# Two-layer streaming encoder on 8 cores: seven prompt cores and a sample core, four-tile fp32 products for the light rows

### Which function is being tuned?

```python
mod = silu(c) @ w_ada[i] + b_ada[i]            # (2048, 6144) per layer; one c for each group
shift, scale, gate = split(mod, 3)
h = rmsnorm(x, g_norm[i]) * (1 + scale) + shift
# layer 0
z = h @ w_in                                   # q, K, V 1024 each; cq, ckv 512 each; kpe 64; gate 2048
o_a = diff_attention(q, K, V)                  # 8 heads, softmax - lam * softmax, chunk-causal
o_b = mla_attention(q_lat, q_pe, ckv, kpe)     # 8 heads over a 512-wide latent
x = x + gate * ((cat(o_a, o_b) * silu(zgate)) @ w_out)      # w_out (2048, 2048)
# layer 1
u, g = split(h @ w_in_pool, 2)                 # (2048, 4096)
d = trailing_means(u) - u                      # windows 2, 4, 8, 16, over 15 rows of state
x = x + gate * (((d @ w_grp) * scale_pool * silu(g)) @ w_out_pool)
y = rmsnorm(x, g_final)                        # also returned: new K, V, ckv, kpe and pool rows
```

### Which lines change?

Cores 0 to 6 each take 74 prompt rows and a halo of 15 (M = 89) over all 512 prompt rows (R = 512). Core 7 takes the sample: the same program, with the cached keys, values and latents brought in by DMA and added to the computed ones, so that a softmax spans NK = 544 keys on each core. There is one `c` per core, so GpSimd sums nothing.
K, V, C, P and three quarters of the gate rows are still split (65 units). The `ada` products, q, cq, the first quarter of the gate, and the products out, u, pg, grp and pout use raw float32 weights. They run in rounds of four matmuls with 32-row stationary tiles at the four column tiles of the array: three tiles of rows for one chunk of 512 columns, and one tile of the fourth chunk. Attention has 16 softmaxes instead of 22; the maximum of each map gets an instruction of its own. Weight slots are 13, later 28 as memory comes free. There are 439 weight units.

```diff
-OWN = NP // CORES
-HALO = 16
-NQ = HALO + OWN
-M = NS + NQ
-R = NS + NP
+PROMPT_CORES = CORES - 1
+OWN = -(-NP // PROMPT_CORES)
+HALO = 15
+M = HALO + OWN
+R = 512
+EXTRA = 32
+NK = R + EXTRA
-SLOTS = 8
-MORE_SLOTS = 4
+SLOTS = 13
+LATER_SLOTS = {"latents": 2, "splits": 4, "keys": 9}
+TILES = 4
+TW = P // TILES
+BLOCKS = -(-M // TW)
-SPLIT_KINDS = ("ada", "K", "V", "C", "P", "q", "cq", "gate", "out", "u", "pg", "grp", "pout")
+SPLIT_KINDS = ("K", "V", "C", "P", "gate")
...
+    def rounds(kind):
+        n_k = PARTS[kind] // 2
+        even = n_k - STAGGER[kind]
+        own = [(k, c) for k in range(even) for c in range(3)] + [(k, c) for c in range(3) for k in range(even, n_k)]
+        fourth = [(k, b) for k in range(n_k) for b in range(BLOCKS)]
+        return [lambda o=o, f=f: round_(kind, *o, *f) for o, f in zip(own, fourth)]
...
# TensorE, "ada"
-                        halves = ((cond4, wh), (cond4, wl)) if s.split is not None else ((cond0, wr),)
-                        for n, (cv, w) in enumerate(halves):
-                            m = mm(PS[0:4, s.bank, :], cv[:, k, :], w[:, kk * COL:(kk + 1) * COL],
-                                   k == 0 and n == 0, k == KT - 1 and n == len(halves) - 1)
+                        for half in range(2):
+                            tile = slice(TW * (2 * kk + half), TW * (2 * kk + half + 1))
+                            m = mm(PS[tile, s.bank, 0:AW], cond32[:, 2 * s.part + kk, :],
+                                   wr[:, kk * COL + half * AW:kk * COL + (half + 1) * AW], s.first, s.last)
# TensorE, "round"
+                    tasks = [(3, s.fourth[0], s.fourth[1], BLOCKS, s.fourth[1])]
+                    tasks += [(s.own[1], s.own[0], b, b, s.own[1]) for b in range(BLOCKS)]
+                    for chunk, k, b, tile, bank in tasks:
+                        t = PLAN.column_unit[s.what, k, chunk // 2]
+                        rows = slice(TW * b, min(TW * b + TW, M))
+                        at = 4 * chunk + k if s.what == "grp" else k
+                        dst = PS[TW * tile:TW * tile + rows.stop - rows.start, COLUMN_BANKS[s.what][bank], :]
+                        m = mm(dst, by_rows[s.what][:, at, rows], place_of(t.slot)[:, chunk % 2 * COL:(chunk % 2 + 1) * COL], k == 0, k == n_k - 1)
# TensorE, wide products
-                        for n, (w, h) in enumerate(((wh, h_hi), (wh, h_lo), (wl, h_hi))):
-                            for a in range(2):
-                                m = mm(PS[0:width, b + a, 0:HALF], w[:, ws], h[:, k, a * HALF:(a + 1) * HALF], ...)
+                            for n, (w, h) in enumerate(((wh, h_hi), (wh, h_lo), (wl, h_hi))):
+                                m = mm(PS[0:width, s.bank + e, :], w[:, at:at + width], h[:, k, :], k == 0 and n == 0, k == KT - 1 and n == 2)
# VectorE, maxima of the differential maps
-                        mine.after(dve.tensor_reduce(t[:, 0:2], PS[0:NQ, f.pair:f.pair + 2, :], AX.X, ALU.max))
-                        dve.tensor_scalar(t[:, 2:4], t[:, 0:2], -scale, None, ALU.mult).then_inc(maxed, 1)
+                        for e in range(2):
+                            mine.after(dve.tensor_reduce(t[:, e:e + 1], PS[0:M, 2 * e:2 * e + 2, 0:HALF], AX.XY, ALU.max))
+                            dve.tensor_scalar(t[:, 2 + e:3 + e], t[:, e:e + 1], -DIFF_SCALE, None, ALU.mult).then_inc(maxed, 1)
# GpSimd: the sums for the second c are gone
-                            pool.tensor_tensor(into, into, w, ALU.add).then_inc(ada_summed[1], 1)
# second norm, behind layer 0: h1 in one VectorE instruction for each 128 columns, no high and low parts
+                    for q in range(4):
+                        k = 4 * s.j + q
+                        ins = dve.tensor_scalar(h1[:, k], PS[:, s.lane, q * M:(q + 1) * M], aff[:, 1, k:k + 1], mod[:, 2, k:k + 1],
+                                                ALU.mult, ALU.add)
# last norm: x * gfin is formed as each chunk of x lands, and only the scale by 1/rms comes after the norm, on VectorE and ScalarE
+                        dve.tensor_tensor(gfin_b[:, cs], x[:, cs], gfin_b[:, cs], ALU.mult).then_inc(x_final, 1)
```

More of the change, by code:

```diff
@@ L11 @@
+import collections
 from contextlib import ExitStack
@@ L130, in add, with more_slots, next_row, unit @@
         return s
[L132 to L136, removed]
+    def more_slots(name):
+        first, count = n.slots, LATER_SLOTS[name]
+        n.slots += count
+        n.fresh.append((n.unit + first, range(first, first + count)))
+        slots_from.update({slot: name for slot in range(first, first + count)})
+    def next_row(kind):
+        bank = n.row_banks[n.row % len(n.row_banks)]
+        n.row += 1
+        n.row_turns[bank] += 1
+        return bank, n.row_turns[bank] - 1
+    def unit(kind, chunk, part=0):
+        split = kind in SPLIT_KINDS
+        while n.fresh and n.fresh[0][0] <= n.unit:
+            n.ring.extendleft(n.fresh.popleft()[1])
+        slot = n.ring.popleft()
+        n.ring.append(slot)
         s = add(kind, chunk=chunk, part=part, unit=n.unit, slot=slot, turn=n.slot_turns[slot],
@@ L145, in unit @@
             s.high = s.split % HIGH
[L146 to L152, removed]
+        if kind == "vada":
+            s.nth = n.vada
+            n.vada += s.last
+            n.vdone += 1
+            s.vdone = n.vdone
+            return s
+        if kind in COLUMN_KINDS:
+            return s
+        n.done += 1
         s.done = n.done
-        if kind in ("out", "pout"):
-            s.bank = OUT_BANKS[chunk]
         if kind in WIDE_KINDS:
@@ L178, in lane, with row, round_ @@
         return s
+    def row(kind, **kw):
+        s = add(kind, **kw)
+        s.bank, s.row_turn = next_row(kind)
+        return s
     def chunk_units(kind, chunk):
         return [lambda p=p: unit(kind, chunk, p) for p in range(PARTS[kind])]
+    def round_(kind, k, c, fourth_k, fourth_b):
+        for key in ((kind, k, c // 2), (kind, fourth_k, 1)):
+            if key not in found.column_unit:
+                part = len([u for u in found.column_unit if u[0] == kind])
+                s = unit(kind, key[2], part)
+                s.k = key[1]
+                found.column_unit[key] = s
+        n.done += 1
+        s = add("round", what=kind)
+        s.own, s.fourth = (k, c), (fourth_k, fourth_b)
+        s.first = kind not in found.bank_turns
+        if s.first:
+            found.bank_turns[kind] = {b: n.row_turns[b] for b in COLUMN_BANKS[kind] if b in ROW_BANKS}
+        n_k = PARTS[kind] // 2
+        if c == 1:
+            found.column_unit[kind, k, 0].done = n.done
+        if c == 2:
+            found.column_unit[kind, k, 1].done = n.done
+        if k == n_k - 1:
+            found.column_done[kind, c] = n.done
+        if (fourth_k, fourth_b) == (n_k - 1, BLOCKS - 1):
+            found.column_done[kind, 3] = n.done
@@ L209, in build_schedule, with take @@
-    early = {(3, 3): ("K", 0), (3, 6): ("K", 1)}
-    for j, a in enumerate(SHIFT0):
+        s.what = made.kind
+        found.expand[made.kind, nth] = s
+        return s
+    def take(items, count):
+        for _ in range(count):
+            if items:
+                items.pop()()
+    late = [*SHIFT1, *SCALE1, *GATE0, *GATE1]
+    chunks = [chunk_units("ada", a) for a in late[:FIRST]]
+    by_vector = []
+    for n_a, a in enumerate(late[FIRST:]):
+        items = chunk_units("vada", a)
+        items[5:5] = [lambda n_a=n_a: expand(late[n_a + FIRST - 1])]
+        by_vector += items
@@ L211, in build_schedule @@
+    by_vector.reverse()
+    for j in range(4):
+        for p in range(8):
+            unit("ada", SCALE0[j], p)
+            if j == 0:
+                add("square", k=2 * p)
+                add("square", k=2 * p + 1)
+            if j and p == 2:
+                expand(SHIFT0[j - 1])
+                add("h", j=j - 1)
+        if j == 0:
+            add("rstd")
         for p in range(8):
-            unit("ada", a, p, plain=p % PLAIN_SHIFT == PLAIN_SHIFT - 1)
+            unit("ada", SHIFT0[j], p)
@@ L213, in build_schedule @@
             if p == 2:
[L214 to L220, removed]
+                expand(SCALE0[j])
+                add("h_scale", j=j)
+            if j and p in (1, 4, 7):
+                unit("K", p // 3, j - 1)
+    for n_c in range(FIRST):
+        for n_g, go in enumerate(chunks[n_c]):
+            go()
+            if n_c == 0 and n_g == 2:
+                expand(SHIFT0[3])
+                add("h", j=3)
@@ L223, in turn_later @@
+    for i in range(3):
+        unit("K", i, 3)
+    if FIRST == 2:
+        expand(late[0])
+    n.row, n.row_banks = 0, ROW_BANKS
     def turn_later(kind, chunk):
@@ L260, in build_schedule, with rows_out_later, go @@
-    light_even, vector_even = len(light) / (len(heavy) - 1), VECTOR_EARLY / (len(heavy) - 1)
-    light_owed, vector_owed = 0.0, 0.0
+    light = rounds("rows")
+    turns = []
+    def rows_out_later(chunk):
+        def go():
+            kind, j = ROWS[chunk]
```

(135 more changed lines are left out.)

1597 lines of the change are left out of this document (690 added, 907 removed).

### What did one profiled run look like?

One profiled execution on the slowest core, in us unless ns is written; L12 is line 12 of the kernel. 1 busy time (PEld: TensorE's weight loads), 2 busy tenths in 40 slices (PEclk: granted clock), 3 DMA queues, 4 the chain that ended last, 5 costly groups with the idle time before them and its releaser, 6 DMA issues.

```text
span 1115.0 us, 16645 instructions; the slowest of 8 cores (1097.8 to 1115.0 us)
## 1 busy us (share of the span) xinstructions
PE 924.8 (83%) x4894; PEld 699.9 (63%) x4894; DVE 840.2 (75%) x920; ACT 586.2 (53%) x881; POOL 409.7 (37%) x296
## 2 busy tenths in 40 slices
PE   4679899889699788989883996779677796999995
PEld 0122269778698688978862875635455664677664
DVE  2386966797867879779679789596877776888786
ACT  3374564555545545454344266254335374777774
POOL 2000004655444636465367479474446200000000
PEclk9889999999889979999995586679898897999998
DMA  8989964757556447666565484553455689899993
GB/s 253 343 268 285 320 212 152 253 194 257 187 186 242 163 159 245 208 231 221 172 192 157 145 284 154 185 160 123 131 183 173 206 277 282 274 328 337 330 333 133
DMA packets 68356, 249.17 MB, mean 223 GB/s; under 512 B 8383, under 2 KB 8448, under 8 KB 67375
## 3 DMA queue, kind: packets, MB, share of 16 engines
q1 hardware_dynamic: 66620, 242.46, 65.7%
q0 software_dynamic: 1648, 5.65, 1.9%
HBM read 245.74 MB, written 2.34 MB: 222 GB/s over the span
## 4 chain that ended last, share of the span: by engine, by line
PE 39%; DVE 25%; DMA 14%; issue 13%; ACT 6%; DVEq 1%; SPq 1%; POOL 0%; ACTq 0%; POOLq 0%
PE banks L818 38%; DMA w_raw<-in_weights 14%; DVE acc L1401 11%; DVE w_lo L1387 5%; ACT w_hi L1165 3%; ACT w_scaled L1150 1%; DVE acc L1398 1%; DVE h_lo L1467 1%; DVE st L1533 1%; DVE pd L1547 0%; SPq L739 0%; DVE xT L1459 0%; DVE ckv_p L1496 0%; DVE st L1536 0%; PE banks L830 0%
## 5 line engine op out<-in xcount | busy, mean ns | idle before, releaser
L1387 DVE TENSOR_TENSOR w_lo<-w_raw,w_hi 128x1024 fp32r<-128x1024 f32 x273 | 359.2, 1339 | 155.5 <-ACT w_hi L1165 153.7
L765 POOL TENSOR_TENSOR acc<-acc,w_scaled 128x512 f32<-128x512 f32 x240 | 377.4, 1572 | 238.4 <-ACT w_scaled L1150 210.8
L1165 ACT ACTIVATE w_hi<-w_raw 128x1024 fp32r<-128x1024 f32 x273 | 283.8, 1054 | 181.9 <-DMA w_raw<-in_weights 131.5
L1401 DVE SCALAR_TENSOR_TENSOR acc<-w_raw,cond,acc 128x512 f32<-128x512 f32 x240 | 297.3, 1239 | 19.7 <-DVE mod L1411 1.5
L1150 ACT ACTIVATE w_scaled<-w_raw,cond 128x512 f32<-128x512 f32 x256 | 169.4, 714 | 84.7 <-DMA w_raw<-in_weights 56.3
L818 PE MATMUL banks<-h_hi,w_hi 128*128 128x272 f32 (+1 forms) x672 | 148.7, 304 | 29.7 <-DVE w_lo L1387 29.7
L818 PE MATMUL banks<-h_lo,w_hi 128*128 128x272 f32 (+1 forms) x672 | 145.1, 299 | 0.0
L818 PE MATMUL banks<-h_hi,w_lo 128*128 128x272 f32 (+1 forms) x672 | 144.1, 297 | 0.0
L818 PEld LDWEIGHTS banks<-h_hi,w_hi 128*128 128x128 f32 (+1 forms) x672 | 111.5, 198 | 40.3 <-issue 39.0
L818 PEld LDWEIGHTS banks<-h_lo,w_hi 128*128 128x128 f32 (+1 forms) x672 | 111.6, 198 | 0.0
L818 PEld LDWEIGHTS banks<-h_hi,w_lo 128*128 128x128 f32 (+1 forms) x672 | 110.3, 196 | 0.0
(11 more groups left out here) (291 smaller groups left out, 1193.1 us busy)
## 6 DMA issues: line engine op xcount, KB each, us to landing
w_raw<-in_weights SPq DMA_DIRECT2D x452, 512.0 KB, 5.6
xT<-in_xT SPq DMA_DIRECT2D x4, 1088.0 KB, 15.5
x<-in_x_rows POOLq DMA_DIRECT2D x1, 896.0 KB, 8.2
scale_b<-in_scale_pool POOLq DMA_DIRECT2D x1, 896.0 KB, 13.7
gfin_b<-in_gfin POOLq DMA_DIRECT2D x1, 896.0 KB, 11.3
out_y<-x SPq DMA_DIRECT2D x4, 224.0 KB, 2.5
out_k<-kT POOLq DMA_DIRECT2D x8, 56.0 KB, 2.3
out_v<-v_p POOLq DMA_DIRECT2D x1, 320.0 KB, 3.3
```

The source lines that it names most:

```text
L765: pool.tensor_tensor(into, into, w, ALU.add).then_inc(ada_summed[1], 1)
L1165: act.activation(hi[:, w.high], raw[:, w.slot], ACT.Copy).then_inc(w_upper, 1)
L1387: dve.tensor_tensor(lo[:, w.slot], raw[:, w.slot], hi[:, w.high].bitcast(F32), ALU.subtract).then_inc(w_lower, 1)
L1401: dve.scalar_tensor_tensor(out=into, in0=w, scalar=cond[:, k, 0:1], in1=into, op0=ALU.mult, op1=ALU.add).then_inc(ada_summed[0], 1)
```

### What were the times without the change?

| | before |
|---|---|
| time, median of 3 runs (lowest to highest) | 1119.2 us (1118.14 to 1120.71) |
| profiled execution, slowest core (core 1) | span 1115.0 us; all cores 1097.8 to 1115.0 |
| PE / PEld busy | 924.8 us (83%) / 699.9 us (63%) |
| DVE busy | 840.2 us (75%) |
| ACT busy | 586.2 us (53%) |
| POOL busy | 409.7 us (37%) |
| DMA | 249.17 MB, mean 223 GB/s |
| mean granted TensorE clock, core 1 | 0.893 |

### What did the forecast say?

The weight stream was taken to bound the last stage, VectorE's splits and sums, with TensorE behind, the middle. Stages of 160 (early), 290 (middle), 220 (attention) and 225 us (last) sum to 895 us, range 820 to 1000.

### What happened to the run time?

Faster: a run takes 22.6% less time than it did.

| | before | after |
|---|---|---|
| time, median (lowest to highest), same chip | 1119.95 us (1118.14 to 1125.92) | 867.56 us (866.88 to 868.13) |
| ratio after / before | | 0.774, 95% interval 0.7717 to 0.7763 |
| span of the profiled execution | 1115.0 us (core 1) | 865.3 us (core 7, the sample's) |
| all cores | 1097.8 to 1115.0 us | 854.8 to 865.3 us |

The kernel is 252 us faster; 895 us was predicted, with 820 to 1000 as the range.

What follows compares the result with a forecast made beforehand.

Steps and rivals of the forecast that it cites:

- Splits: On VectorE: the change takes away 208 of 273 splits, 208 x 1.339 = 278 us.
- Sums: On VectorE: with GpSimd idle, sums fall from 1.239 towards 0.750 us each; 240 sums give back up to 117 us.
- New additions and half maxima: Work the change brings in: some 60 us.
- Rounds: On TensorE: 252 rounds cost about 270 us if four column tiles run together, from 1.06 us per unsplit matmul.
- Early stage: First stage of the kernel: stays at 160 us.
- Middle: Stage of 403 us: 139 units, some 220 us of DMA, 235 of VectorE and TensorE each, at 80% overlap 290 us.
- Attention: Stage of 320 us: loses six softmaxes and all its splits, cheaper sums remain; 220 us, fp32 work at low clock 0.65.
- Last stage: Stage of 223 us: bound by the DMA's weight stream, so it stays near 225 us.
- The way to a slower kernel: On TensorE: four tiles don't overlap, 252 x 3.2 = 800 us more, about 1500 us in all; chance of slower 0.09.

### Why the prediction came true, and which of its terms missed

The kernel went from 1120 to 868 us; 895 was forecast, 820 to 1000 the range. The main cause has two halves: no core sums for a second `c` any more, so that GpSimd falls silent (92 us when the sample's sums alone are left out of the kernel before), and TensorE's own load falls from 925 to 740 us, for the light products by rounds of four matmuls that run side by side. The forecast had both. But it took the last stage to be bound by the weight stream, and the middle by VectorE and TensorE alike; both are bound by TensorE. Its misses by stage (+10, +11, -33 and -18 us) partly cancel, so that the sum came within 30 us is in part luck.

**VectorE, ScalarE and GpSimd do less beside the products.** The forecast said that splits and sums on VectorE, with TensorE behind it, bounded the middle and attention. For the sums the trace of the kernel before bears this out: the queue that starts the weight transfers stood 267 of the middle stage's 408 us until VectorE's sums had freed a slot, against 44 us in the kernel after. VectorE's busy time fell from 840 to 427 us, 281 of it by splits. What paid most of the work taken off these three engines was the end of the sums for the second group's `c`: the kernel before with nothing changed but the sample's weighted sums left out took 1026 us instead of 1119, and VectorE's own sums fell from 1.24 to 0.75 us each; TensorE's part of the chain that ended last rose from 27% to 69% in its middle stage. The Trainium skill, SBUF — State Buffer, section Who interferes with whom, says that VectorE and GpSimd share a port pair as an exclusive lock. The trace agrees in direction: 1.239 us beside GpSimd's sums, 0.749 without. With GpSimd work put back into the kernel after, the sums took 0.96 us and the kernel 24 us more. How much of the 92 us is the port and how much is ScalarE's scaling was not separated.

**TensorE takes over at once, so the new layout had to make TensorE cheaper too.** The kernel before, relieved of the sample's sums and of the light products' splits (one unsplit matmul in place of three split ones), stopped at 1045 us: its middle stage took 359 us with TensorE busy 354. Dropping the splits made its last stage longer, 264 us against 233, because 64 full-width unsplit matmuls of 0.86 us for each product bound it. The kernel after does the same product in 48 rounds of 0.86 us. From the relieved kernel to the kernel after, the early stage takes 3 us more, and the rest falls by 58 us in the middle, 66 in attention and 57 in the last stage, 178 us in all; TensorE is busy 71, 61 and 57 us less in those three. In the last stage the rounds explain it: 185 of them times 0.86 us are 159 us, where the relieved kernel has 252 full-width matmuls there, 217 us, so 58 us less.

**Step by step.**
- Splits: 278 us off VectorE were forecast, 281 came (359.2 to 78.2). As time they are worth less. With VectorE's pass over the 208 unsplit units put back (272 us of its time), the kernel after took 945 us, in part by a lower clock on four cores; core 7, whose clock stayed near that of the kernel after, took 59 us more than without the pass, 21 in the early stage and 26 in the last. In the middle and in attention, where the forecast had put the gain of fewer splits, it costs 4 and 8 us. There the forecast had the right sum by a wrong share: what paid in these two stages was the end of the second group's sums and TensorE's smaller load.
- Sums: up to 117 us back for 240 sums was forecast; each did fall from 1.239 to 0.750 us, which is 117 us. There are 15 fewer of them as well (225), and the group fell from 297 to 169 us.
- New additions and half maxima: some 60 us more on VectorE were forecast. Outside of sums and splits its work is 180 us after and 184 before, so the forecast's total for VectorE, 840 - 278 - 117 + 60 = 505 us, was 78 us too high.
- Rounds: 1.06 us each, 270 us together, was forecast from matmuls of the early stage; measured 0.86 us, 217 us together. The 1.06 us was a mean over two levels of TensorE's clock: of those matmuls two took 1.88 us from 49.67 us on, at a granted clock of 1.00, and two took 3.58 us from 43.27 us on, at 0.50.
- Early stage: 160 forecast, 170 measured, with a DMA share of 0.97. All of `x` now comes ahead of the first weights, and nine units of K stand in the stage. With those moved behind it the stage takes 141 us, but the kernel about 20 us more: in the stage TensorE does K's products while it would wait for weights. The forecast had no such term.
- Middle: 290 forecast, 301 measured, but by other terms. The forecast had 235 us each of VectorE and TensorE at 80% overlap. VectorE is busy 177 us and TensorE 283, 94% of the stage: TensorE bounds it, and its load was 48 us too small in the forecast. The near hit is in good part luck.
- Attention: 220 forecast, 187 measured, the largest miss. (The forecast cut the kernel before at 167, 570 and 890 us and the table at 163, 571 and 882; against its own cuts it had -100 us here and +2 in the last stage, where the table has -124 and -26.) The clock that it was costed at, 0.65, held for a stretch of the kernel before; the granted clock of this stage is 0.87 after (0.76 before), and TensorE's work in it fell by 71 us, from 233 to 162.
- Last stage: 225 forecast on the ground that the weight stream bounds it and its bytes don't change; measured 207. This step was wrong. The DMA engines are nearly full (share 0.88 before, 0.93 after), but TensorE's work ends last in both kernels. TensorE itself waited for no weight transfer in either, while the queue that starts them waited for TensorE to free a slot, 158 us before and 48 after. The chain that ended last, in this stage before and then after:

```profile
by line: PE banks L818 73.7%; DMA w_raw<-in_weights 6.0%; issue 3.3%; ACT w_hi L1165 2.2%; DVE w_lo L1387 2.1%; PE banks L830 1.3%; PE banks L933 1.3%; DVE h_t L1632 1.1%; DVE h_t L1637 1.1%; ACT L1339 1.1%; DVE x L1622 0.9%; DVE h_lo L1645
by line: PE banks L858 88.0%; DVE stage L1562 2.7%; PE banks L874 1.7%; issue 1.4%; ACT stage L1288 1.1%; DVE x L1564 1.0%; DVE h L1592 0.5%; ACT pg L1298 0.4%; ACT gfin_b L1304 0.3%; ACTq L572 0.3%; ACT ss L1293 0.2%; DVE ss L1576 0.2%; DV
```

  The stage got shorter with TensorE's load, 205 to 186 us. It moves 207 us x 305 GB/s = 63 MB instead of 233 x 287 = 67 MB.

**The way to a slower kernel.** The forecast named four tiles that don't overlap, with 800 us more and about 1500 us in all; 895 and 800 would be 1695, and no term says what hides the rest. They overlap fully: the four records of half a round start within 0.01 us, and a round takes as long as one full-width matmul, 0.86 us. With a round made of two matmuls that can't overlap, it took 1.98 us and the kernel 1134 and 1144 us, 1.017 of the kernel before. So with this order of the products the whole gain of 252 us hangs on the overlap. That is not what the tiles are worth over the plain layout: there the same products would be 336 full-width matmuls, by the 0.86 us of one 289 us against the rounds' 217. So an estimate of their worth is 72 us of TensorE's time; no run tried it. The Trainium skill, TensorE: Matmul & The Clock Gate, section Measured speedup vs the span model, gives 2.38x for three column tiles of 32 with 512 columns. Four here take the time of one, so the measurement is better than that figure, and it decides.

**What stays open.** The 58 us in the middle and the 66 in attention that separate the relieved kernel from the kernel after come with a smaller load of TensorE in the traces (wide products of 512 columns for 0.23 us instead of two of 272 for 0.25, K's units moved forward, 16 softmaxes instead of 22, no separate products for the sample and its cache). Only K's place was tried by itself, for about 20 us. The gain of 13 and later 28 slots, of the split maxima and of the shorter norm chains was not tried, and neither was the plain layout of full-width matmuls in the kernel after.

### What carries over to other kernels?

Before an engine is relieved, look in the stage's rows at what stands next: VectorE's relief gave 74 us until TensorE was full at 354 of 359 us. Work for GpSimd is not free when VectorE is the bound; leaving out GpSimd's sums, with ScalarE's scaling for them, gave 92 us. Full DMA engines do not show that the stream bounds a stage: look at which engine waits for a transfer, and at what the queue that starts the transfers waits for. Light float32 products that don't fill the array's width can be laid out as column tiles of 32, filled up with rows of another chunk of columns, but the tiles must be able to run side by side: here a round whose two matmuls could not took 1.98 us instead of 0.86, and the whole gain was lost.

### What did the runs show of the hardware?

- Four unsplit float32 matmuls with 32 stationary columns at four column tiles, 512 moving columns each, take 0.86 us together, the same as one with 112 stationary columns (0.86 us).
- A matmul of 89 rows and one of 25 to 32 rows at the fourth column tile, in turn, take 1.98 us a pair at a granted clock of 1.00, where 1.72 would be twice the single one.
- The same weighted sum of 128x512 on VectorE took 0.749 us with GpSimd silent, 0.960 us with a GpSimd multiplication started behind each sum, and 1.239 us with GpSimd's sums running freely. The `w_lo` pass of 128x1024, which also reads two operands, took 1.22 us with GpSimd silent, 1.41 us with those multiplications, and 1.34 us on the mean of the kernel before (1.54 us in its middle stage, where GpSimd's sums run).
